# Sixteen constant products taken out of the end of the two expert stages, between the last expert's second matrix and the transpositions

### What does this kernel compute?

```python
for layer in range(2):
    ...
    x = x + gt_m * mix
    h = modulate(rms_norm(x, norm_ffn[layer]), sh_f, sc_f)
    x = x + gt_f * hier_moe(h, ...)       # 32 experts, each token in 2 of them
return rms_norm(x, final_norm)

def expert_block(args):                   # per expert: silu(x w1) * (x w3), times w2
    hid = jax.nn.silu(xi @ w1[e]) * (xi @ w3[e])
    return hid @ w2[e]
```

### What does the change do?

The two calls are taken out, and `keep_warm` loses the parameter that only they used. Nothing else differs.

```diff
-        def keep_warm(dst, n, cols=C_EARLY - 1):
+        def keep_warm(dst, n):
 
             for _ in range(n):
-                nc.tensor.matmul(dst[:, 0:cols], ident, kc[:, 0:cols], start=True, stop=True)
+                nc.tensor.matmul(dst[:, 0:C_EARLY - 1], ident, kc[:, 0:C_EARLY - 1], start=True, stop=True)
...
                             two_experts(PAIRS - 1, PAIRS - 1, False, True)
-                            keep_warm(bank[4], 2, 512)
                             add_late(1)
-                            keep_warm(bank[4], 7 if layer else 5, 512)
```

### What did one profiled run look like?

How to read it: one execution, slowest core, us unless ns; L and a number is a source line. 1 busy time by engine, 2 the same in 40 slices (tenths; PEclk the granted TensorE clock), 3 DMA queues, 4 the chain that set the end, 5 groups by cost and what they waited for, 6 DMA issues and landing times.

```text
span 2012.0 us, 26580 instructions
## 1 busy us (share of the span) xinstructions
PE 1691.6 (84%) x11294; PEld 1049.1 (52%) x11294; DVE 606.6 (30%) x1546; ACT 361.9 (18%) x817; POOL 74.2 (4%) x80
## 2 busy tenths in 40 slices
PE   6997879976777667999987776787799998999988
PEld 4756754533333333755544333353378874568753
DVE  1657633211111112662320111111141053311292
ACT  1113213100000001322311100010121223211271
POOL 0000100000000001000000000000100000000000
PEclk9997998988788889999888888898899999999899
DMA  9995326999999999773699999999983343066100
GB/s 352 377 310 209 85 85 255 419 428 428 428 428 429 428 428 409 268 269 123 265 426 422 427 430 428 424 427 428 421 291 139 130 168 115 1 189 201 53 1 32
DMA packets 142766, 582.33 MB, mean 289 GB/s; under 512 B 30940, under 2 KB 42332, under 8 KB 117984
## 3 DMA queue, kind: packets, MB, share of 16 engines
q1 hardware_dynamic: 113504, 558.49, 69.3%
q10 hardware_dynamic: 24000, 10.32, 2.0%
q0 software_dynamic: 5184, 12.43, 1.8%
HBM read 571.41 MB, written 13.11 MB: 291 GB/s over the span
## 4 chain that ended last, share of the span: by engine, by line
PE 50%; DMA 35%; DVE 8%; issue 2%; ACT 2%; PEld 1%; PEldq 1%; SPq 0%; DVEq 0%; ACTq 0%; POOL 0%; POOLq 0%
DMA ring<-in_exp_w_dram 31%; PE bank L735 15%; PE bank L724 6%; PE bank L872 6%; PE bank L2133 5%; PE bank L2497 3%; PE bank L2194 2%; PE bank L2487 2%; DMA ring<-in_hawk_w_mem_kv_dram 1%; PE bank L2139 1%; DMA ring<-in_ada_w_dram 1%; DMA taken_rows<-expert_out,route_rows 1%; PE bank L1999 1%; DVE pair_probs L3273 1%; DVE pair_probs L3258 1%
## 5 line engine op out<-in xcount | busy, mean ns | idle before, releaser
L2133 PE MATMUL bank<-ring,hidden_room 128*32 128x512 f32 x2032 | 291.5, 697 | 165.8 <-DMA ring<-in_exp_w_dram 163.4
L735 PE MATMUL bank<-hT,ring 128*128 128x256 f32 x1344 | 294.0, 381 | 2.6 <-ACTq L167 2.2
L735 PEld LDWEIGHTS bank<-hT,ring 128*128 128x128 f32 x1344 | 256.6, 191 | 39.1 <-issue 2.8
L2133 PEld LDWEIGHTS bank<-ring,hidden_room 128*32 128x32 f32 x2032 | 66.2, 121 | 318.9 <-DMA ring<-in_exp_w_dram 175.8
L2194 PE MATMUL bank<-ring,hidden_room 128*32 128x256 f32 x1984 | 162.4, 481 | 46.7 <-DMA ring<-in_exp_w_dram 30.9
L2394 DVE COPY hidden_room<-bank 128x512 f32<-128x512 f32 x64 | 44.3, 691 | 513.0 <-PE bank L2133 513.0
L2139 PEld LDWEIGHTS bank<-kc,hidden_room 128*128 128x128 f32 x1024 | 133.9, 204 | 73.0 <-issue 65.5
L2139 PE MATMUL bank<-kc,hidden_room 128*128 128x32 f32 x1024 | 141.3, 284 | 3.0 <-DVE hidden_room L2394 1.6
L2194 PEld LDWEIGHTS bank<-ring,hidden_room 128*32 128x32 f32 x1984 | 75.4, 131 | 100.8 <-issue 68.1
L2301 ACT COPY hidden_room<-bank 128x512 f32<-128x512 f32 x64 | 37.5, 586 | 474.8 <-PE bank L2133 474.8
L724 PE MATMUL bank<-ring,hT 128*128 128x512 f32 (+2 forms) x288 | 114.3, 557 | 0.0
(11 more groups left out here) (588 smaller groups left out, 1845.9 us busy)
## 6 DMA issues: line engine op xcount, KB each, us to landing
ring<-in_exp_w_dram SPq DMA_DIRECT2D x189, 2048.0 KB, 26.6
ring<-in_ada_w_dram SPq DMA_DIRECT2D x24, 2048.0 KB, 16.8
ring<-in_hawk_w_in_dram SPq DMA_DIRECT2D x15, 2048.0 KB, 9.2
ring<-in_even_w_in_dram SPq DMA_DIRECT2D x7, 2048.0 KB
ring<-in_gla_w_in_dram SPq DMA_DIRECT2D x6, 2048.0 KB, 20.2
ring<-in_nsa_w_in_dram SPq DMA_DIRECT2D x5, 2048.0 KB, 8.2
ring<-in_even_w_out_dram SPq DMA_DIRECT2D x2, 2048.0 KB
expert_out<-kc POOLq DMA_DIRECT2D x8, 512.0 KB, 9.2
```

The costliest lines, as they stand in the source:

```text
L735: last = nc.tensor.matmul(pair[m // 2][0:rows, (m % 2) * T:(m % 2 + 1) * T], w[:, k, m * P:m * P + rows], src[:, k, :], start=(k == 0), st ...
L2133: last = nc.tensor.matmul(dst[quarters[k % NQ], :], own[:, q, k % 2, k // 2, :], w[:, k, :], start=(k < NQ), stop=(k >= KD - NQ))
```

### How fast was the old version?

| | us |
|---|---|
| median of 3 runs | 2018.76 |
| lowest and highest | 2018.72, 2019.66 |
| the profiled execution | 2013.86 |
| its span, first to last instruction | 2012.0 |

### Did it help?

New time over old: 1.0027, so close to no change.

| | before | after |
|---|---|---|
| median of 13 runs, us | 2018.72 | 2023.18 |
| lowest and highest, us | 2012.44, 2025.30 | 2020.64, 2030.02 |
| ratio, 95% interval | | 1.0027 (1.0016 to 1.0038) |
| span of the profiled execution, us | 2012.0 | 2019.8 |

The kernel became slower by about 0.27%, 5.4 us by the ratio and 4.5 us by the medians. The median lies 1.2 us above the forecast of 2022.0 and inside its range, but on the far side of the 0.2% within which I had put the likeliest case. The ratios further down leave out two executions that were markedly slower than the rest, one in run 12 and one of the kernel before beside it.

What follows compares the result with a forecast made beforehand. PE held 50% and DMA 35% of the wait chain, the removed products none; clock terms 1.35 + 1.5 + 0.74 - 0.4 = +3.2 us on the 2018.76 us median gave 2022.0 us, range 2018.4 to 2026.0.

Steps and rivals of the forecast that it cites:

- Direct worth of the products, nothing: Ends of both layers' experts: removing 6.5 and 8.3 us of PE work starts neither late sums nor transpositions earlier.
- Transpositions at the lower clock: Both layers: sixteen transpositions take 3.54 us at clock 0.50, against 1.97 us at full clock.
- From the transpositions to the projection: Both layers: 1.17 us from last transposition to first projection product; projections start 1.35 us (layer 0), 0.74 us (layer 1) later.
- The stretch at half pace: Both projections: clock returns 7.8 us behind the first transposition, 3.1 us at half pace, costing 1.5 us each.
- rival 1: Both projections: the clock comes back with the transpositions, so they run at full pace; +0.2 us, 2019.0; chance 0.15.
- a sign that I had named for being wrong: Both projections: the forecast is wrong if the clock is 1.00 from the first projection product on.
- The credit in layer 1: Layer 1's projection: new slow stretch of 1.5 us replaces an old one costing 1.9 us, giving -0.4 us.
- The sum: Both layers together: 1.35 + 1.5 + 0.74 - 0.4 = +3.2 us, bounds +0.2 and +7.0 us.
- Chance as the rival: Whole kernel: clock dips elsewhere make the difference, not the removed products; the experiments' first rival, no chance given.
- rival 3: Both projections: transpositions count for nothing for the clock, 1.9 us lost per layer; +4.0 us, 2022.8; chance 0.07.
- Pass-through: Behind both places: PE is dense and loads shift with it, so all of the delay reaches the end.
- rival 5: Later PE work: a clock dip elsewhere moves, about 1.7 us each; 4 us faster would need four fewer; chance 0.09.

Runs made afterwards that it cites:

- run 12: Repeat, unaltered, of the kernel before with 6 and 9 wide products behind the late sums instead of 5 and 7; 0.9981 of the kernel before.
- run 1: Kernel before with the constant products taken out behind layer 0's experts only; ratio 1.0007 to the kernel before.
- run 10: Kernel before without the five or seven products behind the late sums, the two ahead kept; ratio 1.0007 to the kernel before.
- run 9: The changed kernel once more, unaltered; ratio 1.0009 to the kernel before.
- run 2: Kernel before with the constant products taken out behind layer 1's experts only; ratio 1.0007 to the kernel before.
- filled kernel: Kernel before with 6 and 9 wide products behind the late sums instead of 5 and 7; ratios 0.9979 and, repeated, 0.9981.
- run 8: Kernel before with 6 and 9 products behind the late sums, plus one wide product between transpositions and projection; ratio 0.9996 to the kernel before.
- run 4: Kernel before with 6 and 9 wide products behind the late sums instead of 5 and 7, first measurement; 0.9979 of the kernel before.
- run 6: Kernel before without the two products ahead of the late sums, those behind kept; ratio 1.0038 to the kernel before.
- run 7: Kernel before without products ahead; behind the late sums PE waits for x, then issues 3 (layer 0) or 6 (layer 1); ratio 1.0022.
- run 11: Repeat, unaltered, of the kernel before without the two products ahead of the late sums; ratio 1.0018 to the kernel before.
- run 3: Kernel before with one-column products for the wide ones, 10 ahead of the late sums, 24 or 32 behind; ratio 1.0080.
- run 5: Kernel before with fewer one-column products for the wide ones, 8 ahead of the late sums, 10 or 14 behind; ratio 1.0025.

### Why was the prediction right, and which terms were off?

The mechanism was right: the removed products were worth nothing directly, and without them the transpositions and what follows ran at the lower clock. That the number came out so near is in part luck, since two terms were off and their errors nearly cancel: layer 0 was put at 2.85 us and its place shows 1.6, layer 1 at 0.3 and its place shows 2.0.

**Direct worth of the products, nothing: right.** In the changed kernel DVE starts the late sums 2.97 us behind its scaling (808.04 - 805.07), before 3.00; there and in runs 1 and 10 the transpositions follow the scaling by 8.8 us in layer 0, as before. Nothing started earlier for the 15 us of PE work that went.

**Transpositions at the lower clock: right.** I took 3.54 us from the earlier trace rows. Measured were 3.67 and 3.68 us, in both layers and in each of the four profiles without products behind the late sums.

**From the transpositions to the projection: a little short in layer 0.** I took 1.17 us from layer 1. It was 1.16 us there, but 1.36 us in layer 0. The first projection product came 5.03 us behind the first transposition in place of 3.36, +1.67 us where I had +1.35. In layer 1 it was 4.84 us against 3.97, +0.87 against +0.74.

**The stretch at half pace: right in size for layer 1, wrong for layer 0.** I put the return of the clock 7.8 us behind the first transposition in both. In layer 1 the four profiles without products have it at 7.9 to 8.4 us. In layer 0 three of four had it at 3.9 to 4.4 us, ahead of the first projection product. That was rival 1, and a sign that I had named for being wrong. One (run 9) had it at 9.4 us, beyond my value and within the upper bound. So this term was 0 in three profiles and 2.1 us in one (12.86 - 10.73), where I had 1.5 in all. The trace of before had rows for either case and did not tell which.

**The credit in layer 1: wrong, and this is the step that failed.** I set the old slow stretch of 1.9 us against the new one of 1.5, which gave -0.4 us, since the one profile that I had showed it. Run 1 shows the same code without it, and the place is then 2.8 us shorter. Against an execution like that, the change costs 3.4 us in layer 1 (32.3 - 28.9); against the one in the profile of before, 0.6 us. The mean of the two profiles with the old code is 30.3 us and that of the four without products behind the late sums 32.3 us, +2.0 us, where I had +0.3.

**The sum.** Layer 0's place averages 23.4 us in the two profiles with its old code and 25.0 us in the four without products behind the late sums, +1.6 us. With layer 1's +2.0 that makes 3.6 us by the places, against 3.2 forecast. The times give 5.4 us by the ratio of the first measurement and 1.8 us by that of the second (3.2 to 5.2 where both agree). The mechanism is of the size of the loss; that it accounts for all of it is not shown, with so few profiles to average. The dip behind layer 0's place, in three of these four profiles and in neither of the two with the old code, would add 1.3 us on average; that it belongs to the change is not shown.

**Chance as the rival.** Each timed execution has its own mean granted clock on record, and these means are steadier than the times. Over the 34 executions of the kernel before beside run 9 it is 0.923, over the 12 of the changed kernel 0.918, with a standard error of 0.001 each at most. The 29 beside runs 1 and 2 have 0.923, run 1 and run 2 both 0.920: each layer takes about half, which their times could not show. The difference of 0.005 is some 20 us more at the lower level, and the profiles have it where the change is: within the two places and up to L2497 behind the first, 27 and 31 us at 0.50 in the two of the changed kernel and 7 us in that of before. For about half of that time PE has nothing to do, so it costs much less than it would in dense work. So the lower clock comes with the change and is not chance; what stays uncertain is its exact price.

**The rule of the Trainium skill.** "TensorE: Matmul & The Clock Gate", Part 4, says that transpositions do not count as PE being busy in the same way. The page speaks of bf16, this kernel is float32. The windows of the changed kernel speak against it again: 16 transpositions at 0.50 behind 7.04 us of nothing, and 1.00 behind them in layer 0. In layer 1 and in run 9 the clock stayed at 0.50 behind the same burst. So the rule does not hold here as it stands, and rival 3, which it would give, is refuted by layer 0 of three profiles.

**Pass-through.** In the pair of profiles the two places add 1.3 + 0.6 = 1.9 us, and the stretch from the first place to the end of the program grew by 1.7 us. The agreement is chance: between the two, the dip behind layer 0's place added 1.7 us, and the stretch behind layer 1's place was 1.5 us shorter (520.6 us against 522.1). So a single pair of profiles does not show how much passes through. The times, 3.2 to 5.2 us where both measurements agree against 3.6 us in the places, give no sign that it is less than all.

**Chances.** Slower by over 0.2% had 0.38 and within 0.2% had 0.59. The measured 0.27% (0.16 to 0.38) leans to the former. The slip is the credit in layer 1: without it my sum would have been 3.2 + 1.9 = 5.1 us and with half of it 4.2 us, at or beyond the border, and the chances should have been about even. In rival 5 I also counted one dip too few: at 1.7 us each, four fewer give -3.6 us, and a result faster by 4 us would need five.

### What carries over to other kernels?

Work that holds PE's clock costs nothing where PE has nothing else to do and the work ends in time, and its worth stands in the pace of what comes next, so it is judged by the clock at the next burst and not by the chain of waits. It has to leave little of the idle stretch: with wide products ahead, the transpositions ran at full pace behind every idle gap of up to 1.63 us in these profiles, behind three of the four gaps of 2.39 to 2.64 us, and behind none of 3.5 us or more. One-column products did not hold the clock here, and wide ones issued late, behind 4.04 us of nothing, stood in the way. And one profile shows one draw of the clock: before a slow stretch in it is counted as a cost or a credit, the same code should be seen in a second execution.

### What did the runs show of the hardware that I had not expected?

**The draw of the clock is wider than the effects under study.** Start of expert 31's scaling on DVE in layer 0 in run 9, in the timeline of DVE:

```profile
809.63 0.42 DVE L2405 TENSOR_TENSOR hidden_room<-bank,gate_quarters 128x256 f32<-128x256 f32 x1 [2.44 <-PE bank L2194]
```

All fourteen programs are the same up to there, and the start lies between 799.01 (the profile of before) and 809.63 us. The profile that I predicted from was the earliest of all.

**PE seems to wait for a load of instructions, at a place that constant products move.** In layer 0 the first projection has an idle piece with no visible cause, behind its fifth record in the kernel before and in run 2, behind the third in the filled kernels, behind the first in run 8, so one product more ahead of it moves the place forward by two records. The timeline of PE in run 12:

```profile
812.65 0.82 PE L2487 MATMUL bank<-hT,ring 128*16 128x256 f32 x3 [1.40 <-ACTq L167]
814.90 10.08 PE L2487 MATMUL bank<-hT,ring 128*16 128x256 f32 x45 [1.43 <-issue]
```

It took 0.16 us before, 0.58 in run 2, 1.00 in run 4, 1.04 in run 8 and 1.43 here, and is absent in the changed kernel and in all the runs with fewer products there (1, 6, 7, 9, 10, 11). So the change also won back 0.2 to 0.6 us in layer 0, a term that my sum had not. The DMA queue of kind "instruction" tells more. In the window 806 to 818 of the same run it has two packets, of 16 KB each:

```profile
q8 instruction: 2, 0.03, 1.2%
```

The second took from 812.52 to 813.65 us, and PE went on at 814.90, 1.25 us behind it. The other unexplained waits at this place look the same: PE went on 1.25 to 1.48 us behind the landing of such a packet in the kernel before and in runs 2, 4, 8 and 12 (in the projection), and in runs 3, 5 and 7 (ahead of the transpositions, where they waited for "issue"). That fits a fixed point in PE's program at which the next instructions have to be loaded first. It is read from the traces alone: the packet does not say for which engine it is, and no run varied it by itself.

**What stays open.** Taking away only the two products ahead was slower twice (0.38% and 0.18%), while the two places show 0.7 us less than the mean of the old code in one profile and 1.6 us more in the other; the dip behind layer 0's place, in both, adds 1.7 us to either. The filled kernel was faster twice (0.21% and 0.19%, about 4 us), while its places show 1.2 us less than the mean of the old code in layer 1 and 1.5 us more in layer 0. Either something outside the two places answers to the number of products, or the draws of the clock did not average out in the 11 or 12 executions of each. No run here separates the two.
